# Moving one branch projection ahead of the forgetting attention, and reordering its last pairs

## What was changed

`br1`, the projection of the latent branch, moves from behind `T8` to behind `fk2`. `L6` moves ahead of `fv_0`; behind `fv_3` the order `L9, V6, T8, br1, T9, V7` becomes `V6, L9, T8, V7, T9`. Since everything else is derived from the list, the loads of the four blocks of `br1` move ahead of those of `fk3` and the forget values, and the PSUM banks of `br1`, `fk3` and the forget values change places. No product, copy or load is added or removed.

```diff
@@ -74,8 +74,8 @@
 STEPS = ["cq", "mq", "turn2", "g0_0", "mqF", "turn3", "g0_1", "fq", "ckv0", "cqF", "ckv1", "ssq", "fqF", "kf", "ssk", "L0", "uq", "L1",
          "g1_0", "T0", "uqF", "V0", "T1", "g1_1", "V1", "uK0", "uK1", "uK2", "uK3", "uV0", "uV1", "uV2", "uV3",
          "L2", "g2_0", "T2", "L3", "fk0", "V2", "T3", "L4", "g2_1", "V3", "T4", "L5", "fk1", "V4", "T5", "br0",
-         "V5", "fk2", "fk3", "fv_0", "L6", "fv_1", "T6", "L7", "fv_2", "L8", "T7", "fv_3", "L9", "V6", "T8", "br1",
-         "T9", "V7", "V8", "V9", "br2"]
+         "V5", "fk2", "br1", "fk3", "L6", "fv_0", "fv_1", "T6", "L7", "fv_2", "L8", "T7", "fv_3", "V6", "L9", "T8",
+         "V7", "T9", "V8", "V9", "br2"]
```

## What the kernel has to compute

```python
def hybrid_mixer(h, mem, positions, ...):
    proj = h @ w_in
    c_q, c_kv, k_pe, fq, fk, fv, f_logit, mq, gates = jnp.split(proj, splits, axis=-1)
    ...
    o_mla = causal_block_attention(q, k, v_mla, (64 + 32) ** -0.5)          # 8 heads, latent attention
    o_fox = causal_block_attention(fq, fk, fv, 64 ** -0.5, fcum)            # 8 heads, forgetting attention
    o_mem = softmax(mq @ mk.T * 128 ** -0.5) @ mv                           # 4 heads, 256 memory tokens
    g = jax.nn.sigmoid(gates + b_gate).reshape(B, S, 3, D_MODEL)
    merged = (g[:, :, 0] * (o_mla @ w_br_mla)
              + g[:, :, 1] * (o_fox @ w_br_fox)
              + g[:, :, 2] * (o_mem @ w_br_mem))
    return merged @ w_out

x = layer_norm(ALPHA * x + 0.5 * swiglu_ffn(x, ffn1...), ...)
x = layer_norm(ALPHA * x + hybrid_mixer(x, ...), ...)
x = layer_norm(ALPHA * x + 0.5 * swiglu_ffn(x, ffn2...), ...)
```

## Baseline

| what | before |
|---|---|
| time, median of 3 runs | 618.72 us (618.62 to 620.7) |
| span of the profiled execution, its slowest core (core 7); its own time is not listed apart from the runs above | 615.4 us |
| spans of the 8 cores in it | 610.8 to 615.4 us |
| TensorE products busy, share of the span | 595.1 us, 97% |
| VectorE busy, ScalarE busy | 311.6 us, 238.1 us |
| loads over the span | 120.43 MB, mean 196 GB/s |
| TensorE's share of the chain that ended last, and DMA's | 89%, 4% |

### One profiled run, no edit

One profiled execution on the slowest core, in us unless ns is written; L12 is line 12 of the kernel. 1 busy time (PEld: TensorE's weight loads), 2 busy tenths in 40 slices (PEclk: granted clock), 3 DMA queues, 4 the chain that ended last, 5 costly groups with the idle time before them and its releaser, 6 DMA issues.

```text
span 615.4 us, 10331 instructions; the slowest of 8 cores (610.8 to 615.4 us)
## 1 busy us (share of the span) xinstructions
PE 595.1 (97%) x3619; PEld 462.2 (75%) x3619; DVE 311.6 (51%) x459; ACT 238.1 (39%) x357; POOL 61.4 (10%) x45
## 2 busy tenths in 40 slices
PE   7999999999999999999999999998999999979995
PEld 5889999999999999988888876484655775423431
DVE  3788977788789887411011147635644244120001
ACT  4546455545465655453223312316426322101010
POOL 0000000000000000354444430000020000010000
PEclk8999999999999999999999999999899999989999
DMA  8892243434233324289931322999678996999994
GB/s 229 244 263 89 59 150 104 136 106 137 70 96 110 124 84 138 69 273 342 323 122 35 102 69 88 299 327 306 171 235 239 327 348 224 317 323 332 327 333 159
DMA packets 38369, 120.43 MB, mean 196 GB/s; under 512 B 4784, under 2 KB 8512, under 8 KB 38320
## 3 DMA queue, kind: packets, MB, share of 16 engines
q1 hardware_dynamic: 36240, 116.72, 59.0%
q0 software_dynamic: 944, 2.40, 1.7%
q10 hardware_dynamic: 1136, 0.66, 0.5%
HBM read 118.96 MB, written 0.26 MB: 194 GB/s over the span
## 4 chain that ended last, share of the span: by engine, by line
PE 89%; DMA 4%; DVE 2%; issue 2%; ACT 1%; SPq 1%; POOL 0%; DVEq 0%; ACTq 0%; POOLq 0%
PE ps L1384 31%; PE ps L1440 19%; PE ps L1313 14%; PE ps L1331 12%; PE ps L1580 4%; DMA raw_p<-weights 3%; PE ps L1370 2%; PE ps L1341 2%; PE ps L1608 1%; PE ps L1557 1%; DMA raw_first<-weights 1%; PE ps L1565 1%; PE ps L1618 1%; PE ps L1649 1%; PE ps L1447 1%
## 5 line engine op out<-in xcount | busy, mean ns | idle before, releaser
L1384 PE MATMUL ps<-T_hi,whi 128*128 128x256 f32 x304 | 86.0, 283 | 0.0
L1384 PE MATMUL ps<-T_lo,whi 128*128 128x256 f32 x304 | 86.0, 283 | 0.0
L651 ACT ACTIVATE whi<-raw_s 128x1024 fp32r<-128x1024 f32 x57 | 60.2, 1059 | 32.5 <-PE ps L1384 22.9
L1384 PE MATMUL ps<-xhi,whi 128*128 128x256 f32 x228 | 64.6, 283 | 0.2 <-DVE h L1022 0.2
L1384 PE MATMUL ps<-xlo,whi 128*128 128x256 f32 x228 | 64.5, 283 | 0.0
L1384 PE MATMUL ps<-xhi,wlo_s 128*128 128x256 f32 x216 | 61.1, 283 | 0.0
L930 DVE TENSOR_TENSOR wlo_s<-raw_s,whi 128x1024 fp32r<-128x1024 f32 x46 | 56.1, 1222 | 8.2 <-ACT whi L651 6.7
L1384 PEld LDWEIGHTS ps<-T_hi,whi 128*128 128x128 f32 x304 | 58.4, 192 | 0.0
L1384 PEld LDWEIGHTS ps<-T_lo,whi 128*128 128x128 f32 x304 | 58.4, 192 | 0.0
L940 DVE TENSOR_TENSOR hlo<-h,hhi 128x512 fp32r<-128x512 f32 x22 | 16.0, 728 | 82.6 <-ACT hhi L667 82.6
L1440 PE MATMUL ps<-whi,hhi 128*128 128x512 f32 x176 | 54.6, 391 | 0.7 <-DVE wlo_s L930 0.4
(11 more groups left out here) (365 smaller groups left out, 1177.3 us busy)
## 6 DMA issues: line engine op xcount, KB each, us to landing
raw_s<-weights SPq DMA_DIRECT2D x77, 512.0 KB, 5.6
raw_e<-weights SPq DMA_DIRECT2D x28, 512.0 KB, 13.6
raw_r<-weights SPq DMA_DIRECT2D x26, 512.0 KB, 14.4
raw_a<-weights SPq DMA_DIRECT2D x14, 512.0 KB, 14.7
raw_x<-weights SPq DMA_DIRECT2D x13, 512.0 KB, 12.3
raw_q<-weights SPq DMA_DIRECT2D x13, 512.0 KB, 10.8
raw_h<-weights SPq DMA_DIRECT2D x8, 512.0 KB, 4.5
raw_a<-weights SPq DMA_DIRECT2D x7, 384.0 KB, 13.1
```

The costliest lines, as they stand in the source:

```text
L651: nc.scalar.activation(parts_of(n)[0][:], RAW[raw_place[n]][:], ACT.Copy).then_inc(w_hi, 1)
L1384: ins = mm(zone(bank), w_k, xp[:, k, :], start=fresh and k == 0 and i == 0, stop=k == KD // 2 - 1 and i == 2, skip_group_check=not fresh)
```

## Measured

The kernel now needs 0.91% more time.

The changed kernel is slower: the ratio to the kernel before is 1.0091 (1.0071 to 1.011), about 5.6 us on 618.8. Its executions took 622.95, 625.1 and 626.63 us, those of before 618.5 to 620.7. Executions in which two or more cores show a mean granted clock under 0.97, or that are over 1.5% longer than the fastest of their kernel, three of six with the change and one of six before it, are left out of these times and of every ratio. On another chip, in four more executions, the ratio was 1.0094 (1.0063 to 1.0125).

The account below looks back on a forecast made before the run. TensorE was taken as the bound, with weight loads drawing level at the end. Added TensorE time of 5.1 us, perhaps 4.3, less 1.4 absorbed by the final load wait, gave about +3: 621.7 us, range 618.0 to 623.6.

Parts of the forecast that it names:

- The moved projection fills nothing in its new place and leaves a hole behind: Behind fk2: 3.58 us of products leave the last pair's softmax, where they cost nothing, for a place without a TensorE gap.
- The softmax of the last pair is too little covered: In the tail: V6 waits for a copy 0.9 us after the products; probabilities take 3.55 us, only 1.2 us of work beneath.
- L6, the first forget scores, waits 1.3 us for ScalarE's two copies: Directly behind the fourth key block: copies of 1.2 us plus handoff, 1.3 us, formerly covered by the first value block.
- The sum of 4.3 to 5.1 us on TensorE: Total added on TensorE: 3.6 + 1.3 + 0.2 = 5.1 us, perhaps 4.3 where steps overlap.
- The final wait for loads: Last four blocks of the kernel start 1.26 us apart against 0.9 undisturbed; this wait absorbs 1.4 us of the added time.
- then T9, its copy and V9 as before: End of the tail, unchanged by forecast; last value product to third projection 9.7 us against 9.5 before.
- The strongest way to the other side: Projection buffers free some 30 us earlier, loads lose their idle hole near 514 to 519 us; time 617.8 us.
- The rival cause, the order of the loads: Experiments' rival: br1's four weight blocks loaded ahead make the loss; ratio 1.007 to 1.011 with br1 moved alone.

## Review

### Why the prediction was right in direction and too small

About +3 us was forecast, within 618.0 to 623.6 us; the changed kernel took 1.0091 times as long as before, about 5.6 us more, with a median of 625.1 us. The main cause is TensorE's new idle time, 5.4 us up to the forget projection of which a part comes back at the end, and the lower clock of TensorE that followed it. With the new waits filled by products that do nothing, so that no useful step came earlier but the clock stayed at full rate, the kernel took 1.0029 times as long as before (about 1.8 us). By these two ratios some 3.8 of the 5.6 us are clock, 2.4 to 5.3 by their intervals. The two come from different chips; the changed kernel gave 1.0094 on a second one, and there filling the widest wait alone gave 1.0054, 2.5 us less.

- **The moved projection fills nothing in its new place and leaves a hole behind.** Right. With the projection moved alone, TensorE stood 2.48 us before the transpose of the last pair, where the prediction's own terms make 2.35 (3.55 of softmax less 1.2 beneath it). With the new orders alone, the projection left in its old place, that hole was absent.
- **The softmax of the last pair is too little covered.** Right in size: 0.94 us of wait for the value copy and 2.33 to 2.49 us for the exponentials of the last pair. Wrong in place: V7 was to run beneath that softmax and T9 to wait, but V7 itself waited. Its products go to the PSUM bank of the last pair's scores, and the kernel lets it start only when the exponentials of all pairs are done. T9 then followed without a wait, so the sum hardly changed.
- **L6, the first forget scores, waits 1.3 us for ScalarE's two copies.** It waits 1.65 us, 0.35 more than the copies and the handoff were taken for.
- **The sum of 4.3 to 5.1 us on TensorE.** 5.4 us on cores whose clock held (56.4 us from the start of the memory projection to that of the forget projection, against 51.0), a little over the sum. The moved projection costs 3.8 us in its new place, the wait of L6 1.65, and the stretch from the last value product to the forget projection is 9.3 us, not the 9.7 forecast.
- **The final wait for loads, at the last blocks of the kernel, takes 1.4 us of that back.** The direction was right. The second FFN, from its first block to its last, went from 63.4 us on the slowest core before to 61.6 on the slowest core after, so 1.7 us came back there, and between the median cores 2.2. That would leave 3.2 to 3.7 us of the waits, where the kernel with filled waits lost 1.8; the difference is open. The profiled execution of before was a short one: its slowest core spans 615.4 us, those of 18 other executions of it on the filled kernel's chip 616.4 to 619.9.
- **The step that failed is "then T9, its copy and V9 as before"** (T9 is the transpose of the last pair, V9 its product with the values), and the forget projection behind them, taken at its old length: the work behind the new holes was priced at the speed that it had before the change, so the lower clock stood at nothing in the sum. The granted clock fell from full to half (2.4 to 1.2 GHz) at the wide hole, and the forget projection took 5.5 to 5.7 us rather than 3.6 on two of eight cores in one profile of the changed kernel and on five in another. In the four profiles with that hole unfilled (these two, the projection moved alone, and L6 put back) the clock fell there on 23 of 32 cores, and on 15 of them the forget projection was still slow; in four without it (before, new orders with the projection in its old place, and two with idle products in it) on none of 32. Behind L6's 1.65 us the forget values ran 1.6 us late on six of the sixteen cores of the changed kernel, and on one of sixteen in two other profiles with the same wait. Since the slowest core is the metric, a fall on some cores is enough: between the slowest cores of the two profiled executions, whose spans differ by 8.1 us, 5.4 us are waits, 4.1 clock, 0.3 a later start of the memory projection, and 1.7 came back at the end. Of the clock the Trainium skill says, in "TensorE: Matmul & The Clock Gate", section "What's actually happening", that the array gets 1.2 or 2.4 GHz by how busy it has been of late; the trace of the slowest core agrees, with 0.51 granted from 534 to 538 us behind 2.57 us of work in the 6 us to 530, though another core with the same waits kept 1.00. By those two levels the four projection blocks would take an estimated 7.2 us at half clock, twice 3.58; 5.6 was measured, as the clock was back at 1.00 from 538 us.
- **The strongest way to the other side: freed buffers close the idle hole of the loads.** It did not happen. Between the slowest cores of the two profiles the hole kept its length of about four slices of 1.4 us and moved 8 us later with the forget-value steps. The loads nevertheless stopped holding TensorE up at the end, and the moved blocks probably have a part in that. With the projection moved alone no core waited for a load, and the last two loads were issued 112.3 us behind the start of the memory projection (mean of the cores; 112.2 before), although TensorE came over 3 us later. With the new orders alone, TensorE 2.5 us later, they were issued at 115.4, and the last blocks still waited 0.4 to 3.1 us by core.

The rival cause, the order of the loads, is shown wrong by the traces: in the changed kernel no core waited more than 0.2 us for a weight block behind the memory projection, and with the old order of loads and the new orders of the steps the way from the memory to the forget projection still grew by 2.5 us. The ratios point the same way, 1.0034 (1.0007 to 1.0061) for that kernel and 1.0022 with the projection and its loads moved and nothing else.

Open: how the clock's share divides between L6's wait and V7's. Filling V7's wait alone gave 1.0054 (1.0035 to 1.0073), which touches the interval with all three filled (1.0016 to 1.0042), and the two were measured on different chips; putting L6 back alone gave 1.0040. The projection moved alone (0.22%) and the new orders alone (0.34%) add up to 0.56%, less than the 0.91% of both together, but their intervals are too wide to call the rest an interaction. Open too is why, in the changed kernel, one core's clock falls and another's, with the same waits, does not; with the projection moved alone, and with L6 put back, it fell on all eight.

### What to carry to other kernels

On an engine without gaps, a block of independent work is worth its length only where it covers a wait: before moving it, find what will cover the wait that it leaves and what wait it covers in its new place. Price a new gap of TensorE at more than its length: add what the work behind it costs at half clock, on the slowest core, since a fall on any of the eight cores can set the time. If the gap must stay, a few idle products into a free bank are a cheap test of how much of the loss is clock, and here they won back about two thirds of it, by two ratios from two chips.

### What the runs showed of the hardware that was not expected

The clock fell at quite short gaps. One wait of 1.65 us between stretches in which TensorE was busy throughout was enough on seven of the 32 cores in four profiles that had it (0.75 granted from 494 to 500 us on one of them). At waits of 0.94 and 2.3 to 2.5 us a few us apart, the clock fell to half on seven of sixteen cores of the changed kernel, and on all eight with L6 put back; on the slowest core of the changed kernel this came 1.4 us behind the end of the wait, when the work had already resumed, and on another core inside the wait. In the same execution cores with waits equal to within 0.2 us kept 1.00. A fall lasted from about 3 to about 10 us by core. With 2.32 us of idle products in the wide gap it fell there on no core of two profiles.
